# A streaming encoder whose sequence is divided 1184 + 896, with every convolution tap on VectorE

## What was changed

Part A becomes 1184 columns and part B 896. Feed-forward, recurrence and convolution get tiles of their own (A: 400+392+392, 32+128+512+512, 32+384+384+384; B: 448+448, 512+384, 448+448), so the recurrence and the convolution have one tile more each. No tap is on TensorE (`NPT_T` is empty); tap 0 of a prompt tile moves to ScalarE, and the penalty of the taps falls from 1.0 to 0.3. The taps of the sample columns become one product with 31 values for each output and one sum. In norms, the mode `p` adds each pair of channel blocks on VectorE before the ones product (one product for a pair), in place of a cast on ScalarE; `q` does the same for the squares. Part A's feed-forward groups become 8,8,8,8 instead of 6,6,6,6,4,4.

```diff
-FT_A = [(0, 352), (352, 352), (704, 352)]
-FT_B = [(1056, 512), (1568, 512)]
+FT_A = tiles_of(0, [400, 392, 392])
+HT_A, CT_A = tiles_of(0, [NS, 128, 512, 512]), tiles_of(0, [NS, 384, 384, 384])
+FT_B = tiles_of(TB, [448, 448])
+HT_B, CT_B = tiles_of(TB, [512, 384]), tiles_of(TB, [448, 448])
-MT = [(0, 32), (32, 512), (544, 512), (1056, 512), (1568, 512)]
+NPT_T = {}
-LNM = {"F1A": "dxe", "F1B": "dx", "HA": "", "F2A": "dx", "HB": "dxe", "F3A": "dxe", "F2B": "e", "LA": "", "CA": "dxe", "F3B": "de", "LB": "d", "CB": "", "F4A": "x", "F4B": "de"}
+LNM = {"F1A": "pqxe", "F1B": "p", "HA": "pxe", "F2A": "pxe", "HB": "pqxe", "F3A": "px", "F2B": "e", "LA": "p", "CA": "pxe", "F3B": "pe", "LB": "e", "CB": "pxe", "F4A": "px", "F4B": "pqe"}
+PT = 0.3
-GR_A, GR_B = [6, 6, 6, 6, 4, 4], [8, 8, 8, 8]
+GR_A, GR_B = [8, 8, 8, 8], [8, 8, 8, 8]
...
+                if "p" in mode:
+                    V(lambda e, c0=c0, zap=zap: e.tensor_tensor(zb[:, c0, t0:t0 + n], zap()[:, 0, :], zap()[:, 1, :], ALU.add), rd=zr + [nest], wr=zb_r(t0, n, [c0]), n=n, pen=0.2, after=allw)
...
+                if "q" in mode:
...
+                    for x, z in ((0, zq), (1, zq2)):
+                        sq.append(A(lambda z=z: zf(z), lambda zap=zap, x=x: zap()[:, x, :], AF.Square, rd=zr + [nest], wr=[z], n=n, pen=0.3, after=allw + lsq))
...
+                    V(lambda e, c0=c0, zq=zq, zq2=zq2: e.tensor_tensor(zb[:, c0 + 1, t0:t0 + n], zf(zq), zf(zq2), ALU.add), rd=[zq, zq2, nest], wr=zb_r(t0, n, [c0 + 1]), n=n, pen=0.2)
...
+                cs = (c0,) if "p" in mode else (c0, c0 + 1)
+                mm(lambda: b1.v[:, :n], [(lambda: ones[:], lambda c=c: zb[:, c, t0:t0 + n]) for c in cs], b1,
...
+                if not prompt:
+                    tm = Buf(P_y)
...
+                        return e.tensor_tensor(tv(), uw, w_, ALU.mult)
+                    V(wtap, rd=[ru, Rvec, Rar], wr=[tm], n=n * CW, pen=1.0)
+                    V(lambda e, yc=yc, tv=tv: e.tensor_reduce(yc(), tv(), mybir.AxisListType.X, ALU.add), rd=[tm, Rar], wr=[yp], n=n * CW, pen=1.0)
+                    A(yc, yc, AF.Identity, rd=[Rvec], wr=[yp], n=n, bias=vc(BDWO + c), pen=0.2)
-                for k in range(npt, CW):
+                for k in range(npt if prompt else CW, CW):
                     wc = vc(WDWO + c * CW + k)
                     if k == 0:
-                        V(lambda e, yc=yc, tap=tap, wc=wc, c=c: e.tensor_scalar(yc(), tap(0), wc, vc(BDWO + c), ALU.mult, ALU.add),
-                          rd=[ru, Rvec, Rar], wr=[yp], n=n, k=2, pen=1.0)
+                        A(yc, lambda tap=tap: tap(0), AF.Identity, rd=[ru, Rvec, Rar], wr=[yp], n=n, bias=vc(BDWO + c), scale=wc, pen=0.2)
                     else:
                         V(lambda e, yc=yc, tap=tap, wc=wc, k=k: e.scalar_tensor_tensor(yc(), tap(k), wc, yc(), ALU.mult, ALU.add),
-                          rd=[ru, Rvec], wr=[yp], n=n + 50, pen=1.0)
+                          rd=[ru, Rvec], wr=[yp], n=n + 50, pen=PT)
...
-        MA, MB = [[MT[0], MT[1]], [MT[2]]], [[MT[3]], [MT[4]]]
+        grp = lambda a: [a[:2]] + [[t] for t in a[2:]] if a[0][0] == 0 else [[t] for t in a]
```

More of the change, by code:

```diff
@@ L21, with tiles_of @@
 CW = 31
-FT_A = [(0, 352), (352, 352), (704, 352)]
-FT_B = [(1056, 512), (1568, 512)]
+def tiles_of(t0, ns):
+    out = []
+    for n in ns:
+        out.append((t0, n))
+        t0 += n
+    return out
+FT_A = tiles_of(0, [400, 392, 392])
+HT_A, CT_A = tiles_of(0, [NS, 128, 512, 512]), tiles_of(0, [NS, 384, 384, 384])
+TB = sum(n for _, n in FT_A)
+FT_B = tiles_of(TB, [448, 448])
+HT_B, CT_B = tiles_of(TB, [512, 384]), tiles_of(TB, [448, 448])
 FT = FT_A + FT_B
-MT = [(0, 32), (32, 512), (544, 512), (1056, 512), (1568, 512)]
-CUTS = [0, 32, 352, 544, 704, 1056, 1568, 2080]
+HT, CT = HT_A + HT_B, CT_A + CT_B
+WA, WB = max(n for _, n in FT_A), max(n for _, n in FT_B)
+assert all(sum(n for _, n in x) == TB for x in (HT_A, CT_A)) and all(sum(n for _, n in x) == T for x in (FT, HT, CT))
+CUTS = sorted({t0 for t0, n in FT + HT + CT} | {T})
 NU = len(CUTS) - 1
+NPT_T = {}
 LNG, LNB, LBO, NGO, BAO, BGO, WDWO, BDWO, CLGO, CLBO, B2O, NV = 0, 48, 96, 120, 121, 129, 137, 385, 393, 401, 409, 417
-NPE_TAPS = {1: 0, 2: 0, 3: 0, 4: 0, 0: 0}
 DMA_SCRATCH = 4096
-LNM = {"F1A": "dxe", "F1B": "dx", "HA": "", "F2A": "dx", "HB": "dxe", "F3A": "dxe", "F2B": "e", "LA": "", "CA": "dxe", "F3B": "de", "LB": "d", "CB": "", "F4A": "x", "F4B": "de"}
+LNM = {"F1A": "pqxe", "F1B": "p", "HA": "pxe", "F2A": "pxe", "HB": "pqxe", "F3A": "px", "F2B": "e", "LA": "p", "CA": "pxe", "F3B": "pe", "LB": "e", "CB": "pxe", "F4A": "px", "F4B": "pqe"}
 NH = 19
+PT = 0.3
 NPT = 8
-GR_A, GR_B = [6, 6, 6, 6, 4, 4], [8, 8, 8, 8]
+GR_A, GR_B = [8, 8, 8, 8], [8, 8, 8, 8]
 def units(t0, n):
@@ L292, in schedule @@
                 st = max(fin, dma_free)
-                dma_free = st + o.byt / 250e3
+                dma_free = st + o.byt / 300e3
                 fin = dma_free + 2.0
@@ L361, in build_nc @@
         DN = [sb(f"DN{i}", [128, 2, 1024], BF16) for i in range(4)]
-        HB = sb("HB", [128, NH, 512], BF16)
+        HB = sb("HB", [128, NH * 512], BF16)
         SG = sb("SG", [128, 2, 512], F32)
@@ L413, in build_nc @@
         P_dn = Pool("dn", DN)
-        P_h = Pool("h", [HB[:, i, :] for i in range(NH)])
+        P_hB = Pool("hb", [HB[:, WB * i:WB * (i + 1)] for i in range(NH * 512 // WB)])
+        P_hA = Pool("ha", [HB[:, WA * i:WA * (i + 1)] for i in range(NH * 512 // WA)])
+        Rh = R("hspace")
         P_sg = Pool("sg", [SG[:, i, :] for i in range(2)])
@@ L511, in ln_stats @@
             nest = Buf(P_nest)
+            lsq = []
+            zf = lambda z: z.v[:].rearrange("p a b -> p (a b)").bitcast(F32)[:, :n]
             b1, b2, va = Buf(P_bg), Buf(P_bg), Buf(P_vr)
@@ L520, in ln_stats @@
                     A(lambda c0=c0: zb[:, c0:c0 + 2, t0:t0 + n], zap, AF.Copy, rd=zr + [nest], wr=zb_r(t0, n, range(c0, c0 + 2)), n=2 * n, pen=0.3, after=allw)
[L521 to L525, removed]
+                if "q" in mode:
+                    zq2 = Buf(P_zq)
+                    sq = []
+                    for x, z in ((0, zq), (1, zq2)):
+                        sq.append(A(lambda z=z: zf(z), lambda zap=zap, x=x: zap()[:, x, :], AF.Square, rd=zr + [nest], wr=[z], n=n, pen=0.3, after=allw + lsq))
+                        lsq = sq[-1:]
+                    V(lambda e, c0=c0, zq=zq, zq2=zq2: e.tensor_tensor(zb[:, c0 + 1, t0:t0 + n], zf(zq), zf(zq2), ALU.add), rd=[zq, zq2, nest], wr=zb_r(t0, n, [c0 + 1]), n=n, pen=0.2)
+                else:
+                    A(lambda zq=zq: zq.v[:, :, :n], lambda zap=zap: zap(), AF.Square, rd=zr + [nest], wr=[zq], n=2 * n, pen=0.3, after=allw)
+                cs = (c0,) if "p" in mode else (c0, c0 + 1)
+                mm(lambda: b1.v[:, :n], [(lambda: ones[:], lambda c=c: zb[:, c, t0:t0 + n]) for c in cs], b1,
+                   zb_r(t0, n, cs) + [Rones, nest], n, first=c0 == 0, last=c0 == 6)
+                if "q" in mode:
+                    mm(lambda: b2.v[:, :n], [(lambda: ones[:], lambda c0=c0: zb[:, c0 + 1, t0:t0 + n])], b2,
+                       zb_r(t0, n, [c0 + 1]) + [Rones, nest], n, first=c0 == 0, last=c0 == 6)
+                else:
+                    mm(lambda: b2.v[:, :n], [(lambda: ones[:], lambda c=c, zq=zq: zq.v[:, c, :n]) for c in (0, 1)], b2,
+                       [zq, Rones, nest], n, first=c0 == 0, last=c0 == 6)
             A(lambda: va.v[:, :n], lambda: b1.v[:, :n], AF.Square, rd=[b1, nest], wr=[va], n=n, scale=1.0 / D, pen=0.1)
@@ L558, in build_nc, with gu_unit @@
         last = [None]
-        def gu_unit(t0, n, gu):
+        def gu_unit(t0, n, gu, lead):
             bk = []
@@ L567, in gu_unit @@
             last[0] = len(K.ops) - 1
-            sg, h = Buf(P_sg), Buf(P_h)
+            sg, h = Buf(P_sg), Buf(P_hA if t0 < TB else P_hB)
             A(lambda: sg.v[:, :n], lambda: bk[0].v[:, :n], AF.Silu, rd=[bk[0]], wr=[sg], n=n, aset="S")
-            V(lambda e: e.tensor_tensor(h.v[:, :n], sg.v[:, :n], bk[1].v[:, :n], ALU.mult), rd=[sg, bk[1]], wr=[h], n=n)
+            V(lambda e: e.tensor_tensor(h.v[:, :n], sg.v[:, :n], bk[1].v[:, :n], ALU.mult), rd=[sg, bk[1]], wr=[h] + ([] if lead else [Rh]), n=n, after=lead[:1])
+            lead.append(len(K.ops) - 1)
             return h
@@ L576, in down @@
                 mm(lambda b=b: b.v[:, :n], [(lambda j=j, d=d: dns[j // 2].v[:, j % 2, d * 128:(d + 1) * 128], lambda j=j: hs[j].v[:, :n]) for j in range(len(hs))],
-                   b, dns + hs, n, pen=0.2)
+                   b, dns + hs + [Rh], n, pen=0.2)
                 V(lambda e, b=b, d=d: e.scalar_tensor_tensor(xres[:, d, t0:t0 + n], b.v[:, :n], 0.5, xres[:, d, t0:t0 + n], ALU.mult, ALU.add),
@@ L582, in ffn_pass @@
             j0 = 0
+            lead = []
             for gi, nj in enumerate(groups):
@@ L597, in ffn_pass @@
                     for t in tiles:
-                        hs[t].append(gu_unit(t[0], t[1], gus[jj]))
```

(56 more changed lines are left out.)

2 lines of the change are left out of this document (1 added, 1 removed).

## What the kernel has to compute

```python
def trunk(x, hgrn_state, conv_cache, w):
    for i in range(DEPTH):                      # DEPTH = 2, D_MODEL = 1024, D_FF = 4096
        x = layer_norm(ALPHA * x + 0.5 * swiglu(x, ...))
        m = hgrn2_mixer(x, ...) if i % 2 == 0 else conv_mixer(x, ...)
        x = layer_norm(ALPHA * x + m)
        x = layer_norm(ALPHA * x + 0.5 * swiglu(x, ...))

def conv_mixer(x, cache, ...):
    a, gate = jnp.split(x @ w_pw1 + b_pw1, 2, axis=-1)
    u = a * jax.nn.sigmoid(gate)
    u_ext = jnp.concatenate([cache, u], axis=1)
    y = depthwise_conv(u_ext, w_dw) + b_dw      # CONV_W = 31 taps per channel
    y = jax.nn.silu(layer_norm(y, ln_g, ln_b))
    return y @ w_pw2 + b_pw2, u_ext[:, -(CONV_W - 1):]
```

## Where the time went without the edit

| | before |
|---|---|
| median of 3 runs | 3608.89 us |
| the profiled execution | 3614.19 us; span of its slowest core 3612.6 us |
| TensorE (PE) busy | 3475.1 us, 96% of the span |
| VectorE (DVE) busy | 2203.5 us, 61% |
| ScalarE (ACT) busy | 1349.5 us, 37% |
| GpSimd (POOL) busy | 242.7 us, 7% |
| mean granted TensorE clock, core 3 | 0.987 of full speed |
| chain that ended last | PE 85%, DVE 4%, DMA 4%, ACT 4%, issue 3% |

### One profiled run, no edit

How to read it: one execution, slowest core, us unless ns; L and a number is a source line. 1 busy time by engine, 2 the same in 40 slices (tenths; PEclk the granted TensorE clock), 3 DMA queues, 4 the chain that set the end, 5 groups by cost and what they waited for, 6 DMA issues and landing times.

```text
span 3612.6 us, 58695 instructions; the slowest of 8 cores (3599.8 to 3612.6 us)
## 1 busy us (share of the span) xinstructions
PE 3475.1 (96%) x20456; PEld 1894.1 (52%) x20456; DVE 2203.5 (61%) x3858; ACT 1349.5 (37%) x2157; POOL 242.7 (7%) x454
## 2 busy tenths in 40 slices
PE   7999999999999999899999998999999999969998
PEld 4666555454565666566654443444445655634443
DVE  3333755554766654533488887788888768763224
ACT  1111766665776731411161118411451141162113
POOL 0000000000000000000000000000000000000000
PEclk9999999999999999999999999999999999989999
DMA  7544545646454754244435443454453434523442
GB/s 172 91 68 77 94 78 90 100 86 103 82 92 79 119 90 77 47 77 82 76 66 85 82 82 53 70 94 82 71 106 75 84 71 88 91 56 63 81 83 76
DMA packets 92175, 301.40 MB, mean 83 GB/s; under 512 B 13424, under 2 KB 30320, under 8 KB 83696
## 3 DMA queue, kind: packets, MB, share of 16 engines
q0 software_dynamic: 64800, 268.63, 44.6%
q1 hardware_dynamic: 27088, 29.02, 2.7%
HBM read 555.75 MB, written 10.46 MB: 157 GB/s over the span
## 4 chain that ended last, share of the span: by engine, by line
PE 85%; DVE 4%; DMA 4%; ACT 4%; issue 3%; DVEq 0%; ACTq 0%; SPq 0%; POOLq 0%
PE ps L448 80%; PE ps L802 3%; DMA GU<-wgu 3%; PE ps L639 1%; ACT L325 1%; ACT arena L325 1%; ACT xbf L325 1%; DVE xres L534 1%; ACT xres L325 1%; DMA xres<-x 1%; DVE xres L532 0%; DMA WS<-wp 0%; DVE xbf L553 0%; DVE xres L578 0%; ACT ZQ L325 0%
## 5 line engine op out<-in xcount | busy, mean ns | idle before, releaser
L448 PE MATMUL ps<-xbf,GU 128*128 128x352 bf16 (+1 forms) x10240 | 1858.7, 341 | 66.7 <-ACT xbf L325 40.9
L448 PEld LDWEIGHTS ps<-xbf,GU 128*128 128x128 bf16 x10240 | 1001.3, 98 | 877.4 <-issue 87.3
L325 ACT ACTIVATE SG<-ps 128x352 f32<-128x352 f32 (+1 forms) x640 | 328.2, 516 | 1669.7 <-PE ps L448 1349.2
L448 PE MATMUL ps<-HB,DN 128*128 128x352 bf16 (+1 forms) x5120 | 931.0, 339 | 4.8 <-DVE HB L570 4.3
L570 DVE TENSOR_TENSOR HB<-SG,ps 128x352 bf16<-128x352 f32 (+1 forms) x640 | 375.3, 587 | 746.7 <-PE ps L448 695.4
L448 PEld LDWEIGHTS ps<-HB,DN 128*128 128x128 bf16 x5120 | 497.4, 98 | 406.3 <-issue 13.7
L578 DVE SCALAR_TENSOR_TENSOR xres<-ps,xres 128x352 f32<-128x352 f32 (+1 forms) x832 | 475.6, 575 | 339.0 <-PE ps L448 329.4
L812 DVE SCALAR_TENSOR_TENSOR arena<-arena,vecs_sb 128x512 f32<-128x512 f32 (+1 forms) x1088 | 635.1, 637 | 8.3 <-ACT arena L325 1.7
L448 PE MATMUL ps<-xbf,WS 128*128 128x512 bf16 (+1 forms) x1920 | 365.5, 340 | 5.9 <-ACT xbf L325 2.1
L461 POOL DMA_DIRECT2D GU<-wgu x256 | 138.3, 540 | 2294.7 <-PE ps L448 2148.0
L325 ACT ACT_TABLE_LOAD x197 | 252.8, 1283 | 43.8 <-PE ps L448 17.9
(11 more groups left out here) (95 smaller groups left out, 1476.0 us busy)
## 6 DMA issues: line engine op xcount, KB each, us to landing
GU<-wgu POOLq DMA_DIRECT2D x256, 512.0 KB, 5.9
DN<-wdn POOLq DMA_DIRECT2D x128, 512.0 KB, 10.2
WS<-win POOLq DMA_DIRECT2D x32, 1024.0 KB, 10.4
WS<-wp POOLq DMA_DIRECT2D x24, 1024.0 KB, 8.9
DG<-wdg SPq DMA_DIRECT2D x64, 128.0 KB, 2.6
WS<-wout POOLq DMA_DIRECT2D x8, 1024.0 KB, 9.2
xres<-x SPq DMA_DIRECT2D x6, 704.0 KB, 17.7
y<-xres SPq DMA_DIRECT2D x12, 352.0 KB, 2.9
```

The lines of the kernel that those rows point to most:

```text
L325: return lambda e: e.activation(out(), in_(), func, **kw)
L448: ins = e.matmul(out(), l(), r(), start=(first and i == 0), stop=(last and i == npair - 1))
```

## Forecast, written ahead of the run

VectorE, with 1160 us of work at 95% busy, was taken to bound the time between first and last tap: start near 1930, 1220 us long, then about 375, summing to 3525 us, 8 in 10 between 3472 and 3580.

## Measured

Faster: a run takes 3.1% less time than it did.

| | before | after |
|---|---|---|
| median | 3608.89 us (3608.41 to 3611.27, 3 runs) | 3496.19 us (3493.90 to 3496.59, 4 runs) |
| ratio to before, 95% interval | 1 | 0.9685 [0.9666, 0.9704] |
| profiled execution, span of its slowest core | 3614.19, 3612.6 us | 3496.41, 3494.8 us |
| TensorE busy | 3475.1 us | 3346.6 us |
| TensorE idle in the span | 137.5 us | 148.2 us |

The account below looks back on a forecast made before the run.

Parts of the forecast that it names:

- The taps would start at 1930 us and 375 us would remain behind them: Around the taps: first tap some 80 us later, at 1930 us; about 375 us after the last, instead of 444.
- Taps at 384 and 448 columns cost 0.61 and 0.68 us, 703 us in all: On VectorE: 720 taps at 384 columns and 480 at 448 make 765 us, 703 with the overlap of before.
- The samples' product and sum: On VectorE: the product and sum replacing the sample columns' taps, estimated to add 20 us.
- Pair sums, extra tiles +35 us on VectorE; fewer accumulations -35: On VectorE: pair sums and extra tiles add 35 us; fewer and shorter accumulations, 0.575 us each, save about 35.
- the stretch: The time between the first and the last tap: 1320 us before, from 1849 to 3169; forecast at 1220 us.
- VectorE, 95% busy, bounds the stretch: Between first and last tap: VectorE's work becomes 1160 us and sets the length, 1220 us at 95% busy.
- TensorE's work in the stretch falls to 1124 us: Between first and last tap: 1295 less 114 diagonal products, 14 ones products and 43 feed-forward columns, about 1124 us.
- Of 140 us, 55 come back as waiting: Whole kernel: 140 us are taken from TensorE, and 55 come back as waiting for VectorE.
- The strongest way to the other side, VectorE's chain starves TensorE and its clock drops: Rival: dependent taps hold back gate products and accumulations between first and last tap; kernel 3640 us; chance of slower 0.07.
- The division as 1184 and 896: Feed-forwards: each first-part pass gains 43 us, each second-part pass loses 43; minus 43 for TensorE between first and last tap.

## Afterwards

### Why the prediction was right: TensorE's saving mostly stayed, and VectorE, named as the bound, bounded only in part

**The main cause.** The kernel gained 112.7 us (3608.89 to 3496.19) because TensorE, 96% busy before and after, was relieved of 128.5 us of work (3475.1 to 3346.6 us busy) while its idle time grew by only 10.7 us (137.5 to 148.2). The work taken off is above all the 114.3 us of fp32 products that carried 8 of 31 taps in part B. With those taps put back in the new kernel, it took 3567.2 us, 71.0 more, for 93 us more of TensorE's busy time. With the pair sums taken out of its norms it took 3545.9 us, 49.7 more, of which 31.3 are ones products (products with a matrix of ones that take a norm's sums).

**What made the relief usable.** VectorE got 70 us more of taps (705.3 us busy against 635.1), and yet TensorE's idle time hardly grew. That is no matter of capacity alone: before, VectorE stood waiting for TensorE 209.6 us between the first and the last tap, after the change 48.6 us. With the penalty of the taps back at 1.0 (a low rank in the order of VectorE's queue) and all work the same, those waits were 280 us, TensorE stood idle up to 83% of a stretch of 100 us, and the kernel took 3767.7 us, 4.4% more than before the change. The old kernel with nothing changed but its taps moved to VectorE took 3702.0 us. With taps 1 to 30 ranked high as well it took 3710.8: its waits for TensorE fell from 218 to 97 us, but tap 0 of each block kept its low rank, and the blocks' chains ran one after the other instead of in turn (that the one made the other is read from the edit and was not tested), and the same taps took 137 us more of VectorE, busy and idle. So the same trade costs 93 us in one setting and brings 71 in the other. TensorE's relief makes the gain, but only with its companions: with the rank alone undone the kernel is slower than before the change, and with part A's groups alone back at 6,6,6,6,4,4 it took 3600.9 us, 0.2% less than before the change and not 3.1%. The parts do not add up one by one: each was undone alone, and each one changes the order of everything.

**Point by point.**
- *The taps would start at 1930 us and 375 us would remain behind them.* Right: 1932 and 376 us.
- *Taps at 384 and 448 columns cost 0.61 and 0.68 us, 703 us in all.* Right: 0.612 and 0.678 us, 705.3 us busy. The samples' product and sum were put at 20 us; they measured 18.7.
- *Pair sums, extra tiles +35 us on VectorE; fewer accumulations -35.* The term that was mis-sized. Pair sums in the stretch take 20.0 us, but the casts that they replace on VectorE took 14.6; the norms as a whole rose by 6 us and the convolution's other steps, with a tile more, by 4, so the term comes to about +10. Accumulations and gate products of the feed-forwards fell by 26 us. Tap 0, 10.0 us in the stretch, went to ScalarE and had not been counted. VectorE's work thus rose to 1104.9 us in place of the 1160 that were forecast, 33 us above the 1072.0 of before. Summed group by group the rise is some 58 us: in a denser queue more of each instruction overlaps the next (an accumulation of 0.56 us starts at 2999.53, the tap behind it 0.48 us later). Of the 55 us too much, 25 are this term and 25 the overlap.
- *VectorE, 95% busy, bounds the stretch.* Only in part. TensorE is 97.6% busy there, VectorE 93%. With eight of the taps left out, VectorE's busy time fell by 176 us and the kernel's time by only 38.8 us, to 3457.4. With the samples' taps one by one, 30 us more on VectorE cost 18 us (3514.3). Both engines are near their limit; TensorE is nearer.
- *TensorE's work in the stretch falls to 1124 us.* It measured 1158.5. The feed-forward matmuls fell by 20 us and not 43, since more of them ran inside the stretch: behind it TensorE was busy 324 us in place of 392. The ones products fell by 7 us inside the stretch and not 14, though over the whole span they fell by 26 (143.6 to 117.2), as forecast.
- *Of 140 us, 55 come back as waiting.* 128.5 us were taken off and 10.7 came back as idle time in the whole span. The forecast of 3525 us was 29 too high, and the stretch accounts for it: 1187 us against 1220. Inside it two errors stood against each other, TensorE's work 34 us too low and VectorE's 55 too high; the second set the sum.
- *The strongest way to the other side, VectorE's chain starves TensorE and its clock drops.* It did not happen in the changed kernel, but it was the right rival: it is what the new kernel with the taps' penalty at 1.0 and the old kernel with all taps on VectorE show, with 3768 and 3702 us. The rival was given 3640 us and no link to the change of the penalty from 1.0 to 0.3. The sum of works would have been the same without that change, and the time 243 us above the forecast: in that the forecast was lucky.
- *The division as 1184 and 896.* The equal division cost 32 us in the new kernel (3528.7): the last feed-forward of part A is then shorter and covers less of part B's taps, and TensorE is busy only 108 us of 3000 to 3200.

**What stays open.** Groups of 6,6,6,6,4,4 in the new kernel cost 105 us (3600.9). On the core that was read 58 us are lost ahead of the taps, where TensorE drops to 70% busy in one stretch of 100 us with VectorE at 65%, and waits for results of the recurrence. What the groups of 8 change there was not isolated, nor was the old kernel tried with its taps on VectorE and all of them, tap 0 too, ranked high. Of the 50 us that the pair sums bring, 18 are clock and waits that were not taken apart.

### What to carry to other kernels

Moving work from the full engine to one with slack pays only if the slack can be reached: look at what the second engine's idle time waits for, and if it waits for results of the first while independent work stands behind them in its queue, rank that work ahead, so that it fills those gaps. Let two chains of dependent instructions alternate rather than run one to its end. And test a tuned order with its companions: a part that costs 90 us when tried alone can be the one that pays.

### What the runs showed of the hardware that was not expected

- Dependent multiply-adds on VectorE, 512 fp32 columns, take 0.85 us each when one stands right behind the one whose sum it needs (30 in 25.56 us) and 0.66 us when two chains alternate (48 in 31.88 us), though the profile gives each instruction 0.75 us either way. The trace shows a wait on the engine's own semaphore just ahead of each dependent tap. That wait alone costs nothing: in the old kernel with all taps on VectorE at low rank, 516 taps have such a wait for an earlier instruction than the one in front, and start 0.08 us before the one in front has ended. The Trainium skill, "VectorE: DVE Perf Modes", section "The DRAIN you can't avoid", says that a semaphore between VectorE instructions costs nothing extra. For these 516 the trace agrees. Where the wait is for the instruction just in front the runs differ, by about 0.19 us a tap, and the measurement decides.
- TensorE's granted clock was lower where TensorE stood idle. In the old kernel with all taps on VectorE and ranked high it was half, that is 1.2 of 2.4 GHz, over 60 us without a matmul (windows view: busy PE, PEld, DVE, ACT, POOL, then granted clock, DMA share, GB/s):

```profile
3120.00:3180.00 60.00, 15.15 (x49) 4.98 (x46) 54.10 (x77) 7.74 (x13) 1.06 (x2) 0.67 0.26 59
3180.00:3240.00 60.00, 0.00 (x0) 0.00 (x0) 52.88 (x73) 5.63 (x10) 0.00 (x0) 0.50 0.01 2
```

The Trainium skill, "TensorE: Matmul & The Clock Gate", section "Part 1: The HAM clock gate (the "warmup" mystery)", names 1.2 GHz as the idle state and 2.4 GHz as the busy one; by that rule, the trace agrees. The kernel after keeps a mean of 0.986, the one with low rank 0.952 on its profiled core.
- A product over 32 overlapping windows of 31 values (992 elements) and its sum take 1.18 us each on VectorE, 2.4 us for a channel block, against 6.1 us (49.1 / 8) for 30 multiply-adds of 32 columns.
